# Moving the modulation sums of a two-layer hybrid block from TensorE's weight ring to VectorE

### Which function is being tuned?

```python
def hybrid_layer(x, y, c_silu, cc_silu, ada_w, ada_b, ..., need_ctx):
    shift_x, scale_x, gate_x = jnp.split((c_silu @ ada_w + ada_b)[:, None, :], 3, axis=-1)
    shift_y, scale_y, gate_y = jnp.split(cc_silu @ ada_w + ada_b, 3, axis=-1)
    hx = rms_norm(x, norm_w) * (1.0 + scale_x) + shift_x
    hy = rms_norm(y, norm_w) * (1.0 + scale_y) + shift_y
    ... three branches of hx @ w_in and hy @ w_in ...
    x = x + gate_x * merge_branches(ret_x, na_x, gqa_x, mg, w_ret_o, w_na_o, w_gqa_o, w_out)
    if need_ctx:                                  # the first layer alone
        y = y + gate_y * merge_branches(ret_y, na_y, gqa_y, cmg, w_ret_o, w_na_o, w_gqa_o, w_out)
    return x, y
```

### What does the change do?

The 32 modulation tiles leave the weight ring. GpSimd loads them, two at a time, into buffers that are free in that stage (rows of `m`, or a spare place under the later attention buffers). VectorE multiplies a tile by one condition vector, one scalar for each partition, and adds it to a running sum of 128x1024: two vectors for three of the sections, one for the section (1, 2), whose context half is not used. When a section's eight tiles are in, TensorE adds the sum over its partitions by matmuls with a column of ones, four for each vector. Section (0, 2) is summed behind the scores of neighbourhood attention in layer 0, (1, 0) behind the head products of retention in layer 0, (1, 1) behind the merges of layer 0, and (1, 2) behind the scores of neighbourhood attention in layer 1.

```diff
@@ -52,9 +52,9 @@
 
 
 
-ADA_BESIDE = [(0, 2), (1, 0), (1, 1)]
-ADA_LAST = (1, 2)
-ADA_SLOTS = [0] * 4 + [2, 0] * 12
+ADA = [(0, 2), (1, 0), (1, 1), (1, 2)]
+ADA_CONDS = [2, 2, 2, 1]
+ADA_SPARE = 2
 
 
 REC_TILES = [(kind, n) for kind in ("rec_r", "rec_y", "rec_o") for n in range(KC)]
...
@@ -340,14 +330,34 @@
 
         if self.hold:
             return
-        done = t - sum(tile[0] == "ada" for tile in TILES[:t])
-        while self.split_n < min(NS, done + self.ahead + 1):
-            n = SPLIT_TILES[self.split_n]
-            since = sum(tile[0] != "ada" for tile in TILES[max(n - RAW + 1, 0):t])
-            if n >= RAW and not since and self.split_n > done:
-                break
-            self.add("split", t=n)
+        while self.split_n < min(NS, t + self.ahead + 1):
+            self.add("split", t=SPLIT_TILES[self.split_n])
             self.split_n += 1
+
+    def ada_open(self, section, ready):
+
+        self.ada_todo = [(section, k, j) for k in range(KC) for j in range(ADA_CONDS[section])]
+        for k in range(2):
+            self.ada_load(section, k, ready)
+
+    def ada_load(self, section, k, ready=None):
+
+        self.add("ada_load", c=section, k=k, at=self.counts.get("ada_sum", 0), norm=ready)
+
+    def ada_sum(self, count=1):
+
+        for section, k, j in self.ada_todo[:count]:
+            self.add("ada_sum", c=section, k=k, j=j)
+            if j == ADA_CONDS[section] - 1 and k + 2 < KC:
+                self.ada_load(section, k + 2)
+            if j == ADA_CONDS[section] - 1 and k == KC - 1:
+                self.later(2, lambda: self.ada_fold(section))
+        del self.ada_todo[:count]
+
+    def ada_fold(self, section):
+
+        u = self.add("ada_fold", c=section, at=self.counts["ada_sum"], t_use=self.use("T"))
+        self.later(1, lambda: self.add("ada_turn", u=u, layer=ADA[section][0], c=ADA[section][1]))
 
     def fill(self, slots=1):
...
@@ -507,6 +517,8 @@
             u.s_use = s.use("S")
             s.use("S")
             s.add("scores", u=u)
+            if g.branch == "na":
+                s.ada_sum()
             if blocks == 4 or g.branch == "gqa":
                 s.add("scale_probs", u=u)
...
@@ -601,31 +613,23 @@
         gate("ng", g)
         if layer == 0 and c == 0:
             s.add("set_up")
+        if c == 0:
+            s.ada_open(3 if layer else 0, h_norm or first_jobs[0].norm)
         s.drain()
         s.background = softmax_units(g)
 
-    ada = [(section, k) for section in ADA_BESIDE for k in range(KC)] if layer == 0 else []
-    slots = list(ADA_SLOTS) if ada else [0] * len(ADA_SLOTS)
-
-    def ada_tiles():
-        count = slots.pop(0)
-        for section, k in ada[:count]:
-            ada_tile(s, section, k)
-        del ada[:count]
-
+    beside = [1, 2, 1, 1, 1, 2, 1, 1, 2, 1, 2, 1] if layer == 0 else [0] * 12
 
     for h in range(4):
         g = new_group("ret", h)
         if h == 0:
             g.decay = s.add("decay", g=g)
-        key("rk", g)
-        ada_tiles()
-        value("rv", g)
-        ada_tiles()
-        query("rq", g)
-        ada_tiles()
-        gate("rg", g)
-        ada_tiles()
+        if h == 1 and layer == 0:
+            s.ada_open(1, None)
+        for make, name in ((key, "rk"), (value, "rv"), (query, "rq"), (gate, "rg")):
+            make(name, g)
+            if h:
+                s.ada_sum(beside.pop(0))
         s.drain()
         s.background = retention_units(g)
...
@@ -639,7 +643,7 @@
             job = proj("mg", live)
             mg.append(s.add_after_split("merge_gate", job=job, slot=dc % 2, before=merged["mg"][dc % 2], cols=live))
             if branch == "na":
-                ada_tiles()
+                s.ada_sum(2)
         if branch == "gqa":
             s.drain()
         for i, dc in enumerate((2 * q, 2 * q + 1)):
...
@@ -648,11 +652,16 @@
             st = s.add("merge", job=job, dc=dc, br=br, gate=mg[i], cols=live,
                        add_n=s.count("add") if br else None, m_n=s.count("m") if br == 2 else None)
             merged["mg"][dc % 2] = st
+            if branch == "na" and q:
+                s.ada_sum()
 
     na = [g for g in groups if g.branch == "na"]
     ret = [g for g in groups if g.branch == "ret"]
     for q in range(4):
         merge("na", q, na[-1])
+        if layer == 0 and q == 0:
+            s.drain()
+            s.ada_open(2, ret[-1].ret_out)
     s.drain()
     kv = new_group("gqa_kv", 0)
...
@@ -727,25 +730,7 @@
         square(s, norm, dc, 1, up, after_split=True)
         if dc == KC - 1:
             norm_part(s, norm, 0)
-        if layer == 0 and dc % 2:
-            for k in (dc - 1, dc):
-                ada_tile(s, ADA_LAST, k)
     return norm
-
-
-def ada_tile(s, section, k):
-
-    if k == 0:
-        s.section = Step("section", s.count("section"), layer=section[0], c=section[1], t_use=s.use("T"))
-    s.flush()
-    if section != ADA_LAST or k < KC - 2:
-        s.split_ahead(s.tile)
-    s.add("ada_tile", tile=s.tile, u=s.section, k=k)
-    s.tile += 1
-    if k == KC - 1:
-        done = s.section
-        done.tile = s.tile - 1
-        s.later(1, lambda: s.add("ada_turn", u=done))
 
 
 def new_norm(s, cols, how=None, weight=None, adds="pool"):
...
@@ -1211,6 +1196,9 @@
         out_rows = hb("out_rows", [P, 4, P])
         gated = rstd
         attention = ExitStack()
+        hb("under_spare", [P, 2 * 4 * BOTH], stack=attention)
+        spare = hb("spare", [P, 4, D], stack=attention)
+        attention.close()
         o_hi["b"] = hb("ob_hi", [P, 4, BOTH], F32R, attention)
         o_lo["b"] = hb("ob_lo", [P, 4, BOTH], F32R, attention)
         q_s = hb("q_s", [P, 2, 2, BOTH], F32R, attention)
...
@@ -1498,7 +1488,19 @@
         r_jobs = [st.job for st in steps if st.kind == "conv_in"]
         y_jobs = [st.job for st in steps if st.kind == "rec_y"]
         v_jobs = [st.job for st in steps if st.kind == "sg_v"]
-        sections = {(st.u.layer, st.u.c): KC + st.n + 1 for st in steps if st.kind == "ada_turn"}
+        sections = {(st.layer, st.c): KC + st.n + 1 for st in steps if st.kind == "ada_turn"}
+
+        def m_rows(at):
+
+            return m[:, 2 * at:2 * at + 2, :].rearrange("p a b -> p (a b)")
+
+        def ada_sums(section, cond):
+
+            return spare[:, 2 + cond, :] if section == ADA_SPARE else m_rows(cond)
+
+        def ada_raw(section, k):
+
+            return spare[:, k % 2, :] if section == ADA_SPARE else m_rows(2 + k % 2)
 
         block = ctx.enter_context(nc.Block())
...
@@ -1556,6 +1559,16 @@
                 b = bias[:, slot, :, :].rearrange("p h (r c) -> p (h r) c", r=6)
                 window = C_("window").unsqueeze(1).to_broadcast([P, 12, GRID_W])
                 pool.tensor_tensor(b, b, window, ALU.add).then_inc(bias_ready, 1)
+
+            def ada_load_step(st):
+
+                if st.norm is not None and st.c == ADA_SPARE:
+                    pool.wait_ge(o_full, st.norm.o_use + 1)
+                elif st.norm is not None:
+                    pool.wait_ge(h_lo_ready, st.norm.chunks[KC - 1].h + 1)
+                if st.at:
+                    pool.wait_ge(ada_x, st.at)
+                pool.dma_start(ada_raw(st.c, st.k), modulation[KC * st.c + st.k]).then_inc(ada_landed[st.k % 2], 16)
 
             def decay_step(st):
...
@@ -2067,17 +2080,31 @@
                                          in1=par[:, nw:nw + 1].to_broadcast([P, 2]), op0=ALU.add, op1=ALU.mult)\
                     .then_inc(a_ready, 1)
 
+            def ada_sum_step(st):
+
+                c = c_silu[:, st.k, st.j:st.j + 1]
+                tile, v = ada_raw(st.c, st.k), ada_sums(st.c, st.j)
+                if st.n == 0:
+                    dve.wait_ge(set_up_act, 2)
+                if st.j == 0:
+                    dve.wait_ge(ada_landed[st.k % 2], 16 * (KC // 2 * st.c + st.k // 2 + 1))
+                if st.k == 0:
+                    dve.tensor_scalar(v, tile, c, None, ALU.mult).then_inc(ada_x, 1)
+                    return
+                dve.wait_ge(ada_x, st.n)
+                dve.scalar_tensor_tensor(out=v, in0=tile, scalar=c, in1=v, op0=ALU.mult, op1=ALU.add).then_inc(ada_x, 1)
+
             def ada_turn_step(st):
 
                 u = st.u
-                at = PARAM_AT["ada_b"] + 24 * u.layer + KC * u.c
-                dve.wait_ge(tile_used, u.tile + 1)
+                at = PARAM_AT["ada_b"] + 24 * st.layer + KC * st.c
+                dve.wait_ge(ada_summed, u.n + 1)
                 dve.wait_ge(ada_set, KC + st.n)
-                turned = turned_m if (u.layer, u.c) == ADA_LAST else turned_b
+                turned = ada_sums(u.c, 0)[:, 0:SEQ]
                 dve.transpose(turned, T[u.t_use % 2][:, 0:SEQ]).then_inc(t_free[u.t_use % 2], 1)
                 dve.wait_ge(*t_out(u.t_use))
                 b = par[:, at:at + KC].unsqueeze(2).to_broadcast([P, KC, 2])
-                dve.tensor_tensor(ada[:, u.layer, KC * u.c:KC * u.c + KC, :],
```

(87 more changed lines are left out.)

### What does the profiler show before the change?

The page is one execution under the profiler, slowest core; times in us unless marked ns, Lnnn a source line. Parts: engine busy times, 40 slices in busy tenths (PEclk is TensorE's granted clock), DMA queues, the critical chain, the costliest instruction groups (busy, mean ns, idle before and its releaser), DMA issues.

```text
span 1953.6 us, 32393 instructions
## 1 busy us (share of the span) xinstructions
PE 1934.3 (99%) x12094; PEld 1661.3 (85%) x12094; DVE 1244.9 (64%) x1910; ACT 914.4 (47%) x1435; POOL 340.1 (17%) x326
## 2 busy tenths in 40 slices
PE   8999999999999999999999999999999999999998
PEld 6777878777787788998899888998888888998887
DVE  5554443354533655556667886799877886679874
ACT  5444222244432544435555554775544554555553
POOL 1000100111121000301113320004312330203320
PEclk9999999999999999999999999999999999999999
DMA  8222343412233332343355555455556555545553
GB/s 317 90 74 65 130 153 133 146 65 66 68 110 130 130 103 87 101 159 108 110 180 178 191 185 192 148 169 192 184 192 205 185 191 185 172 156 182 191 184 117
DMA packets 79435, 289.27 MB, mean 148 GB/s; under 512 B 8912, under 2 KB 9168, under 8 KB 79312
## 3 DMA queue, kind: packets, MB, share of 16 engines
q1 hardware_dynamic: 77760, 282.13, 43.2%
q0 software_dynamic: 1120, 4.72, 0.8%
q10 hardware_dynamic: 432, 0.72, 0.1%
HBM read 286.49 MB, written 1.05 MB: 147 GB/s over the span
## 4 chain that ended last, share of the span: by engine, by line
PE 90%; issue 8%; ACT 1%; DVE 1%; POOL 0%; DVEq 0%; POOLq 0%; ACTq 0%
PE bank L2618 24%; PE bank L2611 15%; PE bank L2612 13%; PE bank L2613 13%; PE bank L2624 13%; PE bank L2852 2%; PE bank L2835 2%; PE bank L2821 2%; PE bank L2892 1%; PE bank L2682 1%; PE bank L2877 1%; PE bank L2666 1%; PE bank L2742 1%; PE bank L2913 0%; POOL stats L1597 0%
## 5 line engine op out<-in xcount | busy, mean ns | idle before, releaser
L1994 DVE TENSOR_TENSOR w_lo<-raw,w_hi 128x1024 fp32r<-128x1024 f32 x484 | 625.8, 1297 | 251.5 <-ACT w_hi L1700 241.5
L1700 ACT ACTIVATE w_hi<-raw 128x1024 fp32r<-128x1024 f32 x484 | 508.7, 1056 | 432.9 <-PE bank L2624 212.8
L2611 PE MATMUL bank<-h,w_hi 128*128 128x512 f32 (+1 forms) x1312 | 465.6, 355 | 3.4 <-DVE w_lo L1994 1.5
L2612 PE MATMUL bank<-h,w_hi 128*128 128x512 f32 (+1 forms) x1312 | 444.6, 339 | 0.0
L2613 PE MATMUL bank<-h,w_lo 128*128 128x512 f32 (+1 forms) x1312 | 444.1, 338 | 0.0
L2618 PE MATMUL bank<-h,w_hi 128*128 128x512 f32 x1408 | 357.1, 393 | 0.5 <-issue 0.3
L2611 PEld LDWEIGHTS bank<-h,w_hi 128*128 128x128 f32 x1312 | 248.6, 190 | 58.3 <-issue 30.2
L2618 PEld LDWEIGHTS bank<-h,w_hi 128*128 128x128 f32 x1408 | 253.4, 189 | 46.9 <-DVE h L2152 0.5
L2613 PEld LDWEIGHTS bank<-h,w_lo 128*128 128x128 f32 x1312 | 248.9, 190 | 28.2
L2612 PEld LDWEIGHTS bank<-h,w_hi 128*128 128x128 f32 x1312 | 249.4, 190 | 21.8
L2624 PEld LDWEIGHTS bank<-h,w_lo 128*128 128x128 f32 x1408 | 193.7, 190 | 13.5
(11 more groups left out here) (257 smaller groups left out, 2299.1 us busy)
## 6 DMA issues: line engine op xcount, KB each, us to landing
raw<-in_weights SPq DMA_DIRECT2D x516, 512.0 KB, 3.3
early<-in_first SPq DMA_DIRECT2D x10, 512.0 KB, 13.3
bias<-in_rpb POOLq DMA_DIRECT2D x8, 384.0 KB, 3.4
early_o<-in_first SPq DMA_DIRECT2D x4, 512.0 KB, 16.3
x<-in_tokens SPq DMA_DIRECT2D x3, 512.0 KB, 7.1
work<-in_first SPq DMA_DIRECT2D x2, 512.0 KB, 15.7
out<-cols_out SPq DMA_DIRECT2D x4, 256.0 KB, 2.8
con<-in_consts SPq DMA_DIRECT2D x1, 544.0 KB, 18.0
```

Source lines behind the costliest of these rows:

```text
L1700: nc.scalar.activation(w_hi[:, n % SPLIT, :], raw[:, t % RAW, :], ACT.Copy).then_inc(hi_ready, 1)
L1994: dve.tensor_tensor(w_lo[:, t % RAW, :], raw[:, t % RAW, :], w_hi[:, SPLIT_NO[t] % SPLIT, :].bitcast(F32), ALU.subtract).then_inc(lo_ready, 1)
L2611: nc.tensor.matmul(dst, w_hi[:, SPLIT_NO[t] % SPLIT, at], hi, start=start, stop=False, skip_group_check=shared)
L2612: nc.tensor.matmul(dst, w_hi[:, SPLIT_NO[t] % SPLIT, at], lo, start=False, stop=False, skip_group_check=shared)
```

### How long did it take before?

| | value |
|---|---|
| time, median of three runs | 1956.68 us (1955.4 to 1957.35) |
| profiled execution | 1955.3 us, span 1953.6 us |
| TensorE (PE) busy | 1934.3 us, 99% of the span |
| VectorE (DVE) busy | 1244.9 us, 64% |
| ScalarE (ACT) busy | 914.4 us, 47% |
| GpSimd (POOL) busy | 340.1 us, 17% |
| chain that ended last | PE 90%, issue 8%, ACT 1%, DVE 1% |
| weight tiles through the ring | 516 of 512 KB |
| from HBM | 286.49 MB, 147 GB/s over the span |

### Faster or slower?

Change in run time: -0.57%.

The changed kernel takes 1944.31 us (median; 1943.26 to 1944.93) against 1956.04 us in the runs beside it: a ratio of 0.9943, with a 95% interval of 0.9931 to 0.9955, so 11.7 us less. The profiled executions have spans of 1953.6 and 1943.2 us, 10.4 us apart.

The account below looks back on a forecast made before the run. The prediction took TensorE to bound the kernel where the change acts. From 1956.7 us it took off a net 15 us on TensorE and added 3 us of new waits: about 1945 us, between 1939 and 1953.

Parts of the forecast that it names:

- 18 to 19 us for 16 pairs of tiles: TensorE's queue: removing the modulation matmuls saves 1.1 to 1.2 us per pair, some 18 to 19 us.
- all of it: TensorE: the whole net gain of about 15 us lies on the path that sets the end.
- about 4 us: TensorE: the added sums over partitions, three of eight matmuls and one of four, together cost about 4 us.
- 1.30 us: VectorE: each of 56 added passes lasts about as long as the split-weights subtraction, some 70 us, mostly in idle time.
- 3 us of new waits: TensorE: waits caused by VectorE's added passes, tightest behind the scores of layer 0, add 3 us.
- the forecast's reason: Behind layer 0's scores, VectorE idles only 0.90 us, so a 1.3 us pass delays the probabilities by about 0.4 us.
- The other side: Each of 56 passes holds TensorE up 0.4 us, 22 us in all: about 1964 us; chance of over 0.2% slower 0.07.
- The forecast's sum: Whole kernel: 1956.7 us, less 15 net gain on TensorE, plus 3 for new waits, is about 1945 us.

### Why the forecast of 1945 us held, and where its terms missed

The kernel was forecast at 1945 us (1939 to 1953) and took 1944.31. The mechanism held: TensorE sets the end, and what left its queue came off the time. That the number came out within 1 us is in part luck, since terms that missed by about 1 us each way met in it.

**The main cause is TensorE's queue time.** The matmuls on the modulation tiles stood between products on an engine that is busy for 99% of the span, and a pair of tiles held the queue for 1.20 us. With these matmuls alone put back into the changed kernel, on data in place and with the modulation tiles kept out of the weight ring (the buffers that all weight tiles pass through), it took 1960.8 us, 0.4% more than the kernel before, and the span grew by 16.8 us. With the tiles passing through the ring as before but 28 of 32 not multiplied, the kernel before took 1940.1 us, 0.7% less. So the gain does not come from what the ring no longer carries: with the tiles in it and their matmuls gone, TensorE waited only 0.73 and 0.30 us between products where it does not otherwise.

**What was saved.** The forecast took 18 to 19 us for 16 pairs of tiles and put all of the net gain on the path that sets the end. Fifteen pairs gave 18.2 us, read as how much earlier the same matmuls start in the trace after. The step that missed is "all of it": the sixteenth pair stood in the norm between the two layers, where TensorE waits for other engines anyway. That stretch takes 8.56 us with the pair and 8.47 without it at the same clock, so the pair was worth 0.1 us instead of 1.2.

**What the sums over partitions cost.** They were forecast at about 4 us. The four stretches in which one stands grew by 1.3, 1.1, 1.0 and 1.0 us, their waits not counted, 4.4 us in all.

**How long a pass is.** A VectorE pass was taken at 1.30 us from the nearest row, the subtraction of the split weights, and took 1.28; the first pass of each sum, which reads one tensor instead of two, took 0.745. The Trainium skill, "VectorE: DVE Perf Modes" (the perf-mode tier table), gives float32 `tensor_scalar` a 2x mode and `tensor_tensor` 1x only; the trace agrees in direction, with 745 ns for the first pass of a sum, a `tensor_scalar`, against 1294 for the subtraction, a `tensor_tensor` of the same shape.

**What VectorE's new work cost TensorE.** The forecast took 3 us of new waits, for passes that hold up the attention's probabilities. The new waits are of that size, 2.6 us of idle time, but the forecast's reason covers only the smaller part: with 49 of the 56 passes cut to one column, the kernel won back 0.8 us where passes stand. The others are two waits for VectorE's turn of a finished sum (0.32 and 0.65 us), and 1.3 us for q_s (the attention's queries) at the start of layer 1, which did not shrink with the passes cut: there two modulation tiles of 512 KB were issued 1.4 us ahead of the weight tiles. The weight tile that ScalarE needed next landed 5.7 us after its issue, where the median is 3.6, its split came late, and the steps behind it too. With these two loads issued later it landed after 3.7 us, the wait was gone and 1.29 us were won (one execution).

**The other side.** Each of the 56 passes holding TensorE up by 0.4 us, 22 us in all, would have undone the gain. It did not come: the passes cost 0.8 us. In the stretch of neighbourhood attention VectorE went from 27.18 to 34.06 us of 50, and the idle time that was left took them in.

**How the errors met.** By the traces: 18.2 us saved, 4.4 lost to the sums, 0.6 to the wait for the probabilities, 1.0 to the turns, 1.2 to the late weight tile and 0.8 in the norm, where TensorE's granted clock was at 0.50 for 3 us in that execution; with 0.1 us won at the start that is, within 0.1, the difference of 10.25 us at the last norm. (The forecast's sum takes off 12; the medians fell by 11.7.) The missing 1.1 us of the sixteenth pair and the loads, which the forecast left out, stood in for passes that cost less than forecast: that is the luck in it.

### What carries over to other kernels?

Where one engine is busy all the time, small work between its big products is worth its place in the queue, read as the gap it opens between the neighbours (1.20 us a pair here), and it is worth nearly nothing where that engine waits anyway (0.1 us in the norm). Work moved to an engine with enough idle time (busy for 27 of 50 us in the attention stretch before) was almost free here (0.8 us for 49 passes of 1.28 us), while two loads issued at the moment when the ring of weight tiles refills cost at least as much (1.3 us). Setting the same instruction of both traces side by side shows in which stretch a difference arises, and keeps executions that differ at the start (by up to 1.1 us here) from being read as an effect.

### What did the runs show of the hardware that was not expected?

TensorE's granted clock fell to 0.50, its lower level of 1.2 GHz, from 637 to 640 us in one execution of the changed kernel. Ahead of it TensorE had been busy for 5.15 of 6 us and then for 0.57 of one. In the kernel with two loads issued later, with the same matmuls there and 5.15 of 6 and 0.62 of one, it stayed at 1.00, and so it did with the passes cut to one column. It cost that execution about 0.9 us: eight passes took 2.07 us instead of 1.16. The Trainium skill, "TensorE: Matmul & The Clock Gate" (What's actually happening), says that the number of slow matmuls at the start differs between runs of the same kernel. The traces here agree in kind: from 16 to 20 us the mean granted clock was 1.00 in the changed kernel and 0.58 with the passes cut, where TensorE has the same matmuls in both, and in the norm such a difference shows in the middle of a kernel. What made the clock fall there stays open.

Four matmuls into 32 columns each overlap: 16 passes of 0.385 us took 1.07 us in all, so their busy time, not the sum of their durations, is near what they cost. The 1.20 us that such a pair held the queue are 0.13 more: the product ahead of it started 0.33 us before the pair (214.16 and 214.49), where products before it start 0.23 apart, and the first product behind it ran 0.34 us ahead of the next.
